# Removing TensorE's products of constants ahead of known waits

## The diff under test

The helpers `spin` and `spin_in` and all their calls are taken out. Besides the products, each call had a wait for `evac_done` (the accumulator that they wrote had to be free); it goes too. Nothing else differs.

```diff
-        def spin(times, n):
-
-            pe.wait_ge(evac_done, n - 3)
-            k = n % 4 if isinstance(n, int) else None
-            for _ in range(times):
-                mm(acc[:, k, T:T + P], ones[:], ident[:])
-
-        def spin_in(times, base, g, per=1):
-
-            k, q = slot(base, g, per)
-            pe.wait_ge(evac_done, q * 4 + k - 3)
-            for _ in range(times):
-                mm(acc[:, k, T:T + P], ones[:], ident[:])
-
...
         beside_ada("g_sb", 0, both)
-        spin(30, BASE["glu"])
         pe.wait_ge(y_split, 1)
         each(pe, BASE["glu"], 4, half)
         ada_columns(2, side_row[0])
-        spin(24, BASE["p_s5"])
         pe.wait_ge(y_split, 2)
         each(pe, BASE["p_s5"], 8, half)
...
         def stage_b(g, s):
             if s is not None:
-                if g is not None:
-                    spin_in(10, base_b, g, 2)
                 pe.wait_ge(qk_ready, s * 4 + 4)
                 pe.wait_ge(bsc_used, s + 1)
...
         beside_ada("g_ml", 2, both)
-        spin(36, BASE["wout"])
         pe.wait_ge(mg_split, 1)
...
         ada_columns(5, side_row[3])
-        spin(30, BASE["router"])
         channel_sum(2)
-        spin(20, BASE["router"])
...
             squares(i)
-        spin(36, BASE["kv"])
...
         each(pe, BASE["g_c"], 16, both)
-        spin(40, BASE["wout2"])
         pe.wait_ge(mg_split, 2)
         each(pe, BASE["wout2"], 16, deep)
```

## The computation

```python
y = jax.nn.gelu(y.reshape(bsz, seq, S5_WIDTH))
y = y * jax.nn.sigmoid(y @ w_glu.astype(f32))                    # glu
...
qk = jax.nn.silu(causal_depthwise_conv(jnp.concatenate([ml_q, ml_k], axis=-1), ml_conv[l]))
y_ml = mlstm_chunkwise(...)                                      # ml, four heads
...
merged = jax.nn.sigmoid(g_sb) * (y_sb @ p_sb[l]) \
    + jax.nn.sigmoid(g_s5) * (y_s5 @ p_s5[l]) \
    + jax.nn.sigmoid(g_ml) * (y_ml @ p_ml[l])
x = x + gate1[:, None, :] * (merged @ w_out[l])                  # wout
h = modulate(rms_norm(x, norm_moe_g[l]), shift2, scale2)
x = x + gate2[:, None, :] * hierarchical_moe(h, ...)             # router, experts
...
hn = rms_norm_2(h, ln_gain[l])                                   # second block
z = split_columns(hn @ w_in[l] + b_in[l])                        # kv and the rest
...
h = h + merged @ w_out[l]                                        # wout2
```

## The kernel as it stood

| | |
|---|---|
| time, median of 3 runs | 3213.11 us (3210.14 to 3213.53) |
| the profiled execution's own time | 3212.35 us |
| its span | 3210.6 us |
| TensorE matmul busy | 2891.5 us (90%), 20048 instructions |
| TensorE weight load busy | 2402.3 us (75%) |
| GpSimd busy | 1682.0 us (52%) |
| VectorE busy | 1291.0 us (40%) |
| ScalarE busy | 1182.6 us (37%) |
| mean granted TensorE clock | 0.958 |
| matmuls of ones and identity | 492, median 275 ns, first at 584.0 us, last at 2998.0 us |

### Profiler output for the unedited kernel

How to read it: one execution, slowest core, us unless ns; L and a number is a source line. 1 busy time by engine, 2 the same in 40 slices (tenths; PEclk the granted TensorE clock), 3 DMA queues, 4 the chain that set the end, 5 groups by cost and what they waited for, 6 DMA issues and landing times.

```text
span 3210.6 us, 51704 instructions
## 1 busy us (share of the span) xinstructions
PE 2891.5 (90%) x20048; PEld 2402.3 (75%) x20048; DVE 1291.0 (40%) x2025; ACT 1182.6 (37%) x1378; POOL 1682.0 (52%) x1274
## 2 busy tenths in 40 slices
PE   6999889999999999757788768989999999999998
PEld 1688777887998778723344427879988989998998
DVE  1488823224544251421222213437733253324345
ACT  1323343333453433300111104556644446644343
POOL 0000067687785876300000003967779997779798
PEclk8899999999999999879999989989999999999999
DMA  9533348467443677569777893544435554445444
GB/s 396 195 127 124 111 147 301 161 257 278 145 157 120 241 294 256 194 253 413 326 317 315 338 416 144 185 146 146 151 133 191 187 186 157 157 144 188 162 165 143
DMA packets 98628, 679.77 MB, mean 212 GB/s; under 512 B 11584, under 2 KB 15424, under 8 KB 16832
## 3 DMA queue, kind: packets, MB, share of 16 engines
q1 hardware_dynamic: 83088, 602.97, 49.9%
q10 hardware_dynamic: 15408, 74.85, 6.2%
HBM read 770.05 MB, written 2.10 MB: 241 GB/s over the span
## 4 chain that ended last, share of the span: by engine, by line
PE 55%; DMA 9%; DVE 4%; ACT 2%; issue 2%; POOL 2%; SPq 1%; ACTq 1%; DVEq 0%; POOLq 0%
PE acc L569 35%; DMA ring<-in_moe 8%; PE wk L569 7%; PE acc L642 7%; PE acc L646 4%; POOL w_lo L551 2%; DMA side_buf<-in_ada 2%; PE acc L655 2%; ACT w_hi L1287 1%; SPq L501 1%; ACT hb L1287 0%; DVE hb L1843 0%; ACT L1287 0%; DMA stage<-in_main 0%; DVE dl L1843 0%
## 5 line engine op out<-in xcount | busy, mean ns | idle before, releaser
L551 POOL TENSOR_TENSOR w_lo<-stage,w_hi 128x512 fp32r<-128x512 f32 x1268 | 1674.8, 1354 | 1479.8 <-ACT w_hi L1287 987.4
L1287 ACT ACTIVATE w_hi<-stage 128x2048 fp32r<-128x2048 f32 x317 | 603.7, 1907 | 49.7 <-DMA stage<-in_main 49.3
L569 PE MATMUL acc<-xhl,w_hi 128*128 128x256 f32 x4064 | 524.1, 288 | 22.0 <-DVE xhl L1843 10.4
L569 PEld LDWEIGHTS acc<-xhl,w_hi 128*128 128x128 f32 x4064 | 507.5, 195 | 25.9 <-DVE xhl L1843 7.8
L642 PE MATMUL acc<-xhl,w_hi 128*128 128x512 f32 x1536 | 371.3, 394 | 0.0
L642 PEld LDWEIGHTS acc<-xhl,w_hi 128*128 128x128 f32 x1536 | 281.6, 188 | 92.7 <-issue 37.7
L569 PE MATMUL acc<-xhl,w_lo 128*128 128x256 f32 x2032 | 272.8, 288 | 2.0 <-POOL w_lo L551 2.0
L569 PEld LDWEIGHTS acc<-xhl,w_lo 128*128 128x128 f32 x2032 | 257.4, 195 | 5.4 <-issue 2.5
L569 PE MATMUL acc<-h,stage 128*128 128x256 f32 x1024 | 235.5, 386 | 2.9 <-ACT h L1287 2.9
L569 PEld LDWEIGHTS acc<-h,stage 128*128 128x128 f32 x1024 | 193.4, 192 | 40.6 <-issue 15.1
L569 PE MATMUL acc<-ring,xg 128*32 128x512 f32 x1024 | 144.7, 710 | 72.9 <-DMA ring<-in_moe 72.2
(11 more groups left out here) (485 smaller groups left out, 4048.2 us busy)
## 6 DMA issues: line engine op xcount, KB each, us to landing
stage<-in_main SPq DMA_DIRECT2D x317, 1024.0 KB, 4.8
ring<-in_moe SPq DMA_DIRECT2D x192, 1024.0 KB, 10.7
side_buf<-in_ada ACTq DMA_DIRECT2D x64, 1024.0 KB, 4.9
over_lo<-in_moe ACTq DMA_DIRECT2D x48, 1024.0 KB
over_hi<-in_moe ACTq DMA_DIRECT2D x42, 1024.0 KB
stage<-in_ada SPq DMA_DIRECT2D x32, 1024.0 KB, 8.4
stage<-in_sb SPq DMA_DIRECT2D x32, 1024.0 KB, 4.8
x<-in_x ACTq DMA_DIRECT2D x1, 2048.0 KB, 12.7
```

What stands on the lines that cost most here:

```text
L551: last = pool.tensor_tensor(w_lo[:, k % 2, cs], stage[:, k, cs], w_hi[:, k, cs].bitcast(F32), ALU.subtract)
L569: return pe.matmul(o, w, r, start=start, stop=stop)
L1287: return act.activation(o, i, f, **kw)
```

## Forecast, written ahead of the run

TensorE, busy 90% of the span, was taken to bound the kernel where the change acts. Losses of 10 + 6 + 2 = 18 us on 3213 us, a little perhaps absorbed where DMA paces TensorE, gave 3230 us, range 3220 to 3239.

## Measured

Run time stayed within half a per cent, up by 0.34%.

The changed kernel takes 3227.56 us (median of 9 runs, 3221.37 to 3235.88) beside 3213.53 us for the kernel before (9 runs, 3210.14 to 3221.80). The ratio is 1.0034, with a 95% interval of 1.0019 to 1.0050: 6 to 16 us slower, 11 us in the middle. The ratio is taken over all runs and isn't the quotient of the two medians, which stand 14 us apart. In the pair of profiled executions the span grew from 3210.6 to 3219.6 us, by 9.0 us.

The account below looks back on a forecast made before the run.

Parts of the forecast that it names:

- the sum of 18 us: Whole kernel: 10 us in mLSTM passes, 6 at p_s5 and wout2, 2 at glu, wout, router and kv.
- Taking the products out gives nothing back on the path: All pauses: ScalarE or VectorE sets the wait's end, so removing the products gives back nothing on the path.
- Each of the three mLSTM passes loses 3.3 us, 10 us together: mLSTM passes that had products: work behind the pause slows to half speed like the last pass, about 3.3 us each.
- p_s5 and wout2 lose 3 us each: Behind the pauses ahead of p_s5 and wout2: a half-clock stretch like the 6.1 us after glu, 3 us each.
- glu, wout, router and kv lose 2 us together: glu and wout already fall to about half clock despite products; there and at router and kv, 2 us allowed together.
- The rival: the last mLSTM pass is slow because it leaves the loop: Last mLSTM pass: leaving the loop halves its clock, other pauses keep theirs; time stays 3213 us; within 0.2% got 0.10.

## Looking back

### Why the prediction was right

The forecast was 3230 us (3220 to 3239) and slower; 3227.56 us was measured. Direction and mechanism were right; the sum of 18 us was too large, as the ratio stands for 11 us (6 to 16). That the time still came within 3 us of the forecast is partly luck: the kernel before, the base of the forecast, had a median of 3213 us then and of 3218 and 3219 us in two later sessions, so a low base and a high sum partly cancel.

The main cause is the clock. The products gave TensorE something to do in pauses that VectorE and ScalarE end, and at five of these pauses that kept the granted clock at 1.00 (2.4 GHz). Without them it falls to 0.50 (1.2 GHz) and the work behind the pause starts slow: the stretches of p_s5, three mLSTM passes and wout2 grew by 2.5, 7.6 and 2.2 us, 12.3 us together, beside those 11 us. In a second profile of the changed kernel they grew by 11.3 us. With any of these products left in, its stretch kept its old length to a tenth of a microsecond. This is not confined to the profiled runs: the mean granted clock averages 0.956 over the runs of the kernel before (35 and 20 in two sessions) and 0.946 over those of the changed kernel (9 and 10).

Point by point:

- *Taking the products out gives nothing back on the path.* Right. Each ended before the data that it stood in front of: in the kernel before, TensorE still idles 1.5 to 3.4 us behind them (3.4 us ahead of wout2, where the prediction read 2.7 from a window that cuts the idle). The mLSTM pauses are 4.0 us with and without, and the idle that VectorE's splits end ahead of glu and p_s5 rose from 5.2 to 17.5 us, because the products no longer fill it. TensorE did 54.6 us less work and the profiled execution was 9.0 us longer.
- *Each of the three mLSTM passes loses 3.3 us, 10 us together.* The mechanism was right and the size too large: 4.3, 1.6 and 1.7 us, 7.6 in all. The estimate took the last pass of the kernel before for a model, where half clock lasted through the first 9.0 us of work. A pass like that costs 4.1 to 4.3 us (what ten products of its own took off the last pass, and what the first pass lost); behind the same pause of 4.0 us half clock lasted 9.2 us in one of the three passes but 3.2 and 3.4 us in the other two. With only these products out all three lost between 1.5 and 1.7 us. The length goes with the moment at which the clock falls. Where half clock lasted 9.2 us, the clock had already fallen some 0.9 us before the first matmul (0.77 over the last 2.0 us of the pause); in the other two it fell about when that matmul started (0.98 and 1.00 over the last 2.5 and 2.4 us). Of the 16 passes without products in all the profiles, 15 divide this way; in the other one the clock fell 0.8 us after the start and stayed low for 6.8 us.
- *p_s5 and wout2 lose 3 us each.* Right within a microsecond: 2.5 and 2.2 us, from 5.6 and 5.0 us at half clock.
- *glu, wout, router and kv lose 2 us together.* Too large: -1.6 us in the profile, and -0.5 us with only these out. There the clock fell even with the products, so little was left to lose; only wout grew by more than 1 us in these two profiles (1.6 and 1.1 us). More products held it: 43 instead of 30 ahead of glu and 46 instead of 36 ahead of wout kept it at 1.00 and took 2.8 and 1.3 us off those stretches.
- *The rival: the last mLSTM pass is slow because it leaves the loop.* Wrong. The three passes inside the loop look like it once their products are gone (3.6 to 3.8 us for eight matmuls that took 1.99), and the last pass with ten products of its own takes 1.99 us and is 4.1 us shorter.

One reading of the profile pair has to be corrected by the others. The last mLSTM pass got 2.4 us shorter in the changed kernel, and glu 0.9 us. That isn't the change: a kernel that kept the products at glu and in the mLSTM, and lost only those ahead of p_s5 and wout2, shows -2.5 and -1.3 us there too. The one profile of before had a long slow stretch at both places. This hides part of the loss when one trace is subtracted from one other: 3.3 us, as it happens the whole gap between the 12.3 us of the five pauses and the 9.0 us by which the spans differ.

What stays open is the split of the loss by place. It rests on the traces, one for each kernel and two for the changed one, since single groups move the time by less than the runs scatter (the kernel before ran between 3206.5 and 3228.9 us in one session). By time, the three groups taken out alone come to 1.3 us (mLSTM), 3.2 us (p_s5 and wout2) and -1.6 us (glu, wout, router and kv), 3 us together against 11 us for all of them; each is uncertain by 4 to 5 us, so the gap isn't clear of noise. By the medians, putting the mLSTM products back left 7 us (4 to 10) where the traces would have 4.7.

The mLSTM share is the least certain. The mean clock over all runs is 0.954 with the products ahead of p_s5 and wout2 out, and 0.951 with those ahead of glu, wout, router and kv out, both below the 0.956 of the kernel before. (What falls within a pause lowers it too, at no cost.) With only the mLSTM products out it stays 0.956, 0.0002 below and uncertain by 0.001, though the 9.5 us at half clock behind its three pauses in the profile would take off 0.0015 by themselves; with only these put back it stays at the changed kernel's 0.946, where the scatter is twice as large. So the profiles show what these products do in each pass, and the averages don't show that the whole run gains by it.

What sets the moment at which the clock falls was not tried, nor how much idle a filler may leave. In the kernel before about the same idle stood ahead of glu and ahead of wout2; the clock was 0.50 behind the first and 1.00 behind the second (start, length, what, [idle before it, what ended that]):

```profile
594.28 0.58 PE L569 MATMUL acc<-yh,w_hi 128*128 128x256 f32 x1 [3.37 <-DVE yl L1843]
...
3001.72 0.36 PE L569 MATMUL acc<-dh,w_hi 128*128 128x256 f32 x1 [3.44 <-DVE dl L1843]
```

### What to carry to other kernels

Work that feeds nothing can still earn its place: before taking filler out of a pause, look at the granted clock behind the pause and at a like pause that has none. Price it by the work that would run at half clock, not by the filler's own busy time: taking out 54.6 us of it here gave back nothing. And filler pays only where it holds the clock: at glu, wout, router and kv it didn't, and at the two of them where a longer filler was tried it did.

### What the runs showed that was not expected

The last gate's stretch, where no kernel has an edit, took 5.4 us longer in two of the seven profiles of changed kernels. Timeline of VectorE in a window that cuts off its later rows, and of TensorE behind it, in the kernel with more products:

```profile
3129.00 8.85 DVE L1845 TENSOR_TENSOR hb<-merged,rinv 128x1024 f32<-128x1024 f32 x1
...
3149.31 6.81 PE L569 MATMUL acc<-xhl,w_hi 128*128 128x256 f32 x32 [6.86 <-ACT w_hi L1289]
```

GpSimd in the same window:

```profile
3127.97 8.80 POOL L551 TENSOR_TENSOR w_lo<-stage,w_hi 128x512 fp32r<-128x512 f32 x7
```

VectorE's first 128x1024 product took 8.85 us and ended 1.1 us after GpSimd's seven subtractions in a row were done (3136.77 us); each of the next three took 1.21 us. In the kernel before the two engines alternated: each product took 2.3 to 2.4 us and the four 9.13 us in all, beside 12.25 us here. ScalarE's next chunk then came late and TensorE paused 6.86 us instead of 1.67. The Trainium skill's page "SBUF — State Buffer" (section "SBUF: two separate sides") says that VectorE, with two inputs in SBUF, and GpSimd take a shared pair of ports by an exclusive lock for a whole instruction. The alternation agrees with that; that one of them can wait for seven in a row is what these rows add, and no run here isolates it.
